# Attention biases of a streaming-encoder layer: A's made per group on chip, C's relative to the far keys

**Profiler page.** One profiled execution on the slowest core, in us unless ns is written; L12 is line 12 of the kernel. 1 busy time (PEld: TensorE's weight loads), 2 busy tenths in 40 slices (PEclk: granted clock), 3 DMA queues, 4 the chain that ended last, 5 costly groups with the idle time before them and its releaser, 6 DMA issues.

```text
span 3644.5 us, 33798 instructions
## 1 busy us (share of the span) xinstructions
PE 2448.8 (67%) x10840; PEld 1189.5 (33%) x10840; DVE 2235.2 (61%) x5446; ACT 764.5 (21%) x1750; POOL 1958.9 (54%) x2064
## 2 busy tenths in 40 slices
PE   8887688776777767757667766767654345445555
PEld 4644345443333444432223443432221111111111
DVE  2322876658556776685555776695556677667750
ACT  2431222232121312230122222230111101011001
POOL 0000354545455665655555665665557777666763
PEclk9888897878988887768888877778776667667668
DMA  7333899998999999999999999999999999999996
GB/s 236 117 108 137 321 384 345 358 358 312 405 405 404 388 400 367 394 371 404 408 406 400 397 394 375 395 371 404 408 396 409 409 409 409 409 409 409 409 409 237
DMA packets 427462, 1320.09 MB, mean 362 GB/s; under 512 B 54280, under 2 KB 75920, under 8 KB 425112
## 3 DMA queue, kind: packets, MB, share of 16 engines
q0 software_dynamic: 294912, 1073.87, 75.1%
q1 hardware_dynamic: 132376, 244.06, 18.3%
HBM read 1290.69 MB, written 32.60 MB: 363 GB/s over the span
## 4 chain that ended last, share of the span: by engine, by line
DMA 38%; PE 28%; DVE 16%; POOL 9%; issue 6%; ACT 2%; SPq 0%; DVEq 0%; POOLq 0%; ACTq 0%
DMA v_ring<-peer_v,idx_v 20%; PE ps L2076 7%; DMA u_ring<-peer_u,idx_u 7%; DVE u_ring L1635 6%; PE ps L1814 6%; DMA front<-peer_u,idx_u 6%; POOL u_ring L926 4%; POOL v_ring L940 3%; DMA front<-peer_v,idx_v 3%; PE ps L1933 3%; PE ps L2009 3%; DMA front<-c_bias_all 2%; PE ps L1998 2%; POOL front L940 1%; PE ps L2106 1%
## 5 line engine op out<-in xcount | busy, mean ns | idle before, releaser
L1635 DVE CUSTOM_DVE_ANT_0 u_ring<-u_ring,ps 128x1024 f32<-128x1024 f32 x884 | 1064.4, 1217 | 476.4 <-DMA u_ring<-peer_u,idx_u 464.0
L926 POOL DMA_INDIRECT u_ring<-peer_u,idx_u x884 | 843.4, 954 | 946.0 <-DVE dots L1635 378.5
L940 POOL DMA_INDIRECT v_ring<-peer_v,idx_v x848 | 809.1, 954 | 572.2 <-PE ps L2076 338.0
L2076 PE MATMUL ps<-v_ring,spread 128*32 128x512 f32 x3392 | 606.7, 850 | 652.4 <-DMA v_ring<-peer_v,idx_v 652.3
L1814 PE MATMUL ps<-front 128*128 128x512 f32 x1024 | 462.0, 608 | 2.1 <-ACT front L1177 2.1
L2076 PEld LDWEIGHTS ps<-v_ring,spread 128*32 128x32 f32 x3392 | 122.4, 136 | 949.0 <-issue 946.6
L2076 PE MATMUL ps<-front,spread 128*32 128x512 f32 x704 | 137.7, 922 | 222.9 <-DMA front<-peer_v,idx_v 222.9
L1814 PEld LDWEIGHTS ps<-front 128*128 128x128 f32 x1024 | 196.0, 195 | 273.7 <-issue 273.3
L1635 DVE CUSTOM_DVE_ANT_0 front<-front,ps 128x1024 f32<-128x1024 f32 x140 | 170.1, 1220 | 108.5 <-DMA front<-peer_u,idx_u 107.3
L2009 PE MATMUL ps<-front 128*128 128x512 f32 x512 | 234.4, 615 | 0.0
L940 POOL DMA_INDIRECT front<-peer_v,idx_v x176 | 168.6, 958 | 62.8 <-issue 49.7
(11 more groups left out here) (237 smaller groups left out, 3019.5 us busy)
## 6 DMA issues: line engine op xcount, KB each, us to landing
front<-w_in SPq DMA_DIRECT2D x76, 1024.0 KB, 11.7
front<-w_out SPq DMA_DIRECT2D x32, 1024.0 KB, 12.9
front<-peer_w_query SPq DMA_DIRECT2D x32, 1024.0 KB, 12.2
u_ring<-peer_u,idx_u POOLq DMA_INDIRECT x884
v_ring<-peer_v,idx_v POOLq DMA_INDIRECT x848, 11.9
front<-c_bias_all SPq DMA_DIRECT2D x32, 320.0 KB, 6.9
front<-x SPq DMA_DIRECT2D x16, 512.0 KB, 7.1
front<-cs_rows SPq DMA_DIRECT2D x8, 1024.0 KB, 8.1
```

What stands on the lines that cost most here:

```text
L926: nc.gpsimd.indirect_dma_start(row, None, io["peer_u"][0], bass.IndirectOffsetOnAxis(ap=k.idx_u[:, t % 2, j:j + 1], axis=0)).then_inc(here ...
L940: nc.gpsimd.indirect_dma_start(row, None, io["peer_v"][0], bass.IndirectOffsetOnAxis(ap=k.idx_v[:, m % 2, column:column + 1], axis=0)).the ...
L1635: nc.vector.tensor_tensor_reduce(out=row, in0=row, in1=k.un_ps, scale=1.0, scalar=0.0, op0=ALU.mult, op1=ALU.add, accum_out=k.dots[:, t % ...
L2076: last = mm(k.acc_ps[32 * j:32 * j + 32, half * 512:(half + 1) * 512], centres[:, at:at + 32], row[:, half * 512:(half + 1) * 512], start= ...
```

**Starting point.**

| what | value |
|---|---|
| median of 3 runs | 3631.8 us (3628.43 to 3638.65) |
| profiled execution: own time, span | 3646.23 us, 3644.5 us |
| TensorE busy | 2448.8 us (67%) |
| VectorE busy | 2235.2 us (61%) |
| GpSimd busy | 1958.9 us (54%) |
| ScalarE busy | 764.5 us (21%) |
| moved by DMA | 1320.09 MB, mean 362 GB/s |
| of it by the gathers' queue | 1073.87 MB, 75.1% of the DMA engines' time |
| of it by the queue of plain loads and stores | 244.06 MB, 18.3% |

**Computes.**

```python
# SEQ 1024, CHUNK 64, 8 heads in A, 8 in C; A sees 2 chunks, C 9 chunks
def band_distance(n_band):                      # i: query in its chunk, j: key in the band
    return i + (n_band - 1) * CHUNK - j
# A: softmax with sinks
bias = -slopes[:, :, None, None] * jnp.abs(band_distance(2))
# C: softmax without sinks
rel = jnp.clip(band_distance(9), -63, 256) + 63
bias = rel_bias[:, rel]                         # per head, 320 learned values
scores = einsum(q, kb) * HEAD_DIM ** -0.5 + bias
# then h += concat(y_a, y_b, y_c) @ w_out, and
h = h + peer_ffn(rmsnorm(h), ...)               # per token 8 x 16 experts: rows of peer_u and peer_v
```

**Change tried.** A's distances stay in SBUF as one table, `dist` (128x256, masked places set to 1e30), and ScalarE multiplies it by each head's slope at the start of each group; the table `a_bias_all` in HBM goes. For C the value of the far keys (distance 256 and more) is subtracted from each head's row, which leaves the softmax as it was; the two far tiles of keys then have bias 0 but for the mask, which VectorE writes per group, and only the 384 near columns go through HBM.

```diff
+C_NEAR = 3 * P
+C_FAR = C_KEYS - C_NEAR
...
+        self.dist = sb("dist", [P, 2 * P])
...
-        self.ext = in_yT(320, C_KEYS + P)[0:C_HEADS]
+        self.ext = in_yT(320, C_NEAR + P)[0:C_HEADS]
...
-        self.ext_rows = dram("ext_rows", (C_HEADS, C_KEYS + P))
-        self.skew = dram("skew", (C_HEADS, P * (C_KEYS + P)))
-        self.c_bias_all = dram("c_bias_all", (P, C_HEADS * C_KEYS))
-        self.a_bias_all = dram("a_bias_all", (P, A_HEADS * 2 * P))
+        self.ext_rows = dram("ext_rows", (C_HEADS, C_NEAR + P))
+        self.skew = dram("skew", (C_HEADS, P * (C_NEAR + P)))
+        self.c_bias_all = dram("c_bias_all", (P, C_HEADS * C_NEAR))
...
     def load_c_bias(g, i):
-        sp.dma_start(k.c_bias[:, i % 2, :], k.c_bias_all[:, i * C_KEYS:(i + 1) * C_KEYS]).then_inc(k.bias_in[i % 2], 16)
+        sp.dma_start(k.c_bias[:, i % 2, C_FAR:], k.c_bias_all[:, i * C_NEAR:(i + 1) * C_NEAR]).then_inc(k.bias_in[i % 2], 16)
...
-        sp.dma_start(every[0:CHUNK, :, C_KEYS - CHUNK:], masked[0:CHUNK]).then_inc(k.ext_out, 16)
-        sp.dma_start(every[CHUNK:P, :, 0:CHUNK], masked[CHUNK:P]).then_inc(k.ext_out, 16)
+        sp.dma_start(every[0:CHUNK, :, C_NEAR - CHUNK:], masked[0:CHUNK]).then_inc(k.ext_out, 16)
...
-            sp.dma_start(every[0:CHUNK, i, 0:C_KEYS - CHUNK], sheared[0:CHUNK, 0:C_KEYS - CHUNK]).then_inc(k.skew_cut, 16)
-            sp.dma_start(every[CHUNK:P, i, CHUNK:], sheared[CHUNK:P, CHUNK:C_KEYS]).then_inc(k.skew_cut, 16)
+            sp.dma_start(every[0:CHUNK, i, 0:C_NEAR - CHUNK], sheared[0:CHUNK, 0:C_NEAR - CHUNK]).then_inc(k.skew_cut, 16)
+            sp.dma_start(every[CHUNK:P, i, :], sheared[CHUNK:P, 0:C_NEAR]).then_inc(k.skew_cut, 16)
...
-    def load_a_bias(g):
-        filled(("q_s", g * GT - 1, QUERY_UNITS - 1))
-        sp.wait_ge(k.a_bias_out, 16)
-        sp.dma_start(k.a_bias.rearrange("p h n -> p (h n)"), k.a_bias_all).then_inc(k.a_bias_in, 16)
...
-        elif step == ("p", 0, "cv", 1):
-            sp.wait_ge(k.a_dist, 2)
-            sp.dma_start(k.a_bias_all, k.a_bias.rearrange("p h n -> p (h n)")).then_inc(k.a_bias_out, 16)
...
-        elif kind == "n1" and at[0]:
-            load_a_bias(at[0])
...
+    def a_bias(g):
+
+        if g == 0:
+            act.wait_ge(k.a_dist, 2)
+        else:
+            b = k.bank["q_s", g * GT - 1, QUERY_UNITS - 1]
+            act.wait_ge(k.filled[b.place], b.n + 1)
+        for i in range(A_HEADS):
+            slope = float(np.float32(2.0 ** (-8.0 * (i + 1) / A_HEADS)))
+            act_fn(k.a_bias[:, i, :], k.dist[:], ACT.Copy, scale=-slope).then_inc(k.a_bias_full, 1)
...
     def z(t, u):
         _, ps, copied_ = filled(("z", t, u))
-        if t < GT:
-            act.wait_ge(k.a_bias_out, 16)
...
             n1(*at)
+            a_bias(*at)
...
+        ts(k.ext, k.ext, k.head_row[:, REL_SIZE - 1:REL_SIZE], None, ALU.subtract).then_inc(k.ext_made, 1)
...
-        for i in reversed(range(A_HEADS)):
-            slope = float(np.float32(2.0 ** (-8.0 * (i + 1) / A_HEADS)))
-            chain.link(ts(k.a_bias[:, i, :], k.a_bias[:, 0, :], -slope, None, ALU.mult))
...
+        chain.link(nc.vector.memset(early[:, 2 * P - CHUNK:2 * P], -NEG))
+        chain.link(nc.vector.memset(early[:, 0:CHUNK], -NEG))
+        nc.vector.memset(late[:, 0:2 * CHUNK], -NEG).then_inc(k.a_dist, 1)
...
+    def far_bias(g, i):
+
+        dve.wait_ge(k.xn_full, GT * (g + 1))
+        far = k.c_bias[:, i, 0:C_FAR]
+        chain.link(nc.vector.memset(far, 0.0))
+        nc.vector.memset(far[CHUNK:P, 0:CHUNK], NEG).then_inc(k.far_made, 1)
+
     def c_s(g, half, no):
         b, ps, copied_ = filled(("c_s", g, half, no))
+        if half == 0 and no == 0:
+            dve.wait_ge(k.far_made, 2 * (g + 1))
...
+        elif kind == "c_bias":
+            far_bias(*at)
```

More of the change, by code:

```diff
@@ L604, in __init__ @@
         (self.mix_in, self.gains_in, self.rows_in, self.taps_in, self.sub_in, self.row_in, self.consts_made, self.a_dist, self.ext_made,
-         self.ext_out, self.skew_out, self.skew_cut, self.a_bias_out, self.a_bias_in, self.sub_out, self.sub_here, self.rows_ready,
+         self.ext_out, self.skew_out, self.skew_cut, self.far_made, self.a_bias_full, self.sub_out, self.sub_here, self.rows_ready,
          self.qk_ready, self.zeroed, self.steps_made, self.row_gain_in, self.act_link, self.dve_link, self.w_free, self.n1_root,
@@ L615, in __init__ @@
             "mix_in gains_in rows_in taps_in sub_in row_in consts_made a_dist ext_made "
-            "ext_out skew_out skew_cut a_bias_out a_bias_in sub_out sub_here rows_ready "
+            "ext_out skew_out skew_cut far_made a_bias_full sub_out sub_here rows_ready "
             "qk_ready zeroed steps_made row_gain_in act_link dve_link w_free n1_root "
@@ L659, in sync_program @@
     rows = lambda ap, t: ap[t * P:(t + 1) * P, :]
-    pitch = C_KEYS + P
+    pitch = C_NEAR + P
     every = k.c_bias_all.rearrange("q (h m) -> q h m", h=C_HEADS)
@@ L719, in keep_bias_rows @@
     def keep_bias_rows():
-        sp.wait_ge(k.ext_made, 3)
+        sp.wait_ge(k.ext_made, 2)
         sp.dma_start(k.ext_rows, k.ext).then_inc(k.ext_out, 16)
         masked = k.neg.rearrange("q (h m) -> q h m", h=C_HEADS)
-        sp.dma_start(every[0:CHUNK, :, C_KEYS - CHUNK:], masked[0:CHUNK]).then_inc(k.ext_out, 16)
-        sp.dma_start(every[CHUNK:P, :, 0:CHUNK], masked[CHUNK:P]).then_inc(k.ext_out, 16)
+        sp.dma_start(every[0:CHUNK, :, C_NEAR - CHUNK:], masked[0:CHUNK]).then_inc(k.ext_out, 16)
     def repeat_bias_rows():
-        sp.wait_ge(k.ext_out, 48)
+        sp.wait_ge(k.ext_out, 32)
         sp.dma_start(k.skew.rearrange("h (q m) -> h q m", q=P), k.ext_rows.unsqueeze(1).broadcast_to([C_HEADS, P, pitch])).then_inc(k.skew_out, 16)
@@ L896, in gpsimd_program @@
     fill.link(nc.gpsimd.memset(k.ones[:], 1.0))
-    nc.gpsimd.iota(k.a_bias[:, 0, :], pattern=[[-1, 2 * P]], base=P, channel_multiplier=1,
+    nc.gpsimd.iota(k.dist[:], pattern=[[-1, 2 * P]], base=P, channel_multiplier=1,
                    allow_small_or_imprecise_dtypes=True).then_inc(k.a_dist, 1)
@@ L1344, in make_c_bias @@
         dve.wait_ge(k.row_in, 16)
-        far = C_KEYS - 1 - REL_PAST
-        nc.vector.tensor_copy(k.ext[:, far:far + REL_SIZE], k.head_row[:, ::-1]).then_inc(k.ext_made, 1)
+        far = P - 1
+        chain.link(nc.vector.tensor_copy(k.ext[:, far:far + REL_SIZE], k.head_row[:, ::-1]))
         chain.link(ts(k.ext[:, 0:far], k.head_row[:, REL_SIZE - 1:REL_SIZE].broadcast_to([C_HEADS, far]), 1.0, None, ALU.mult))
-        rest = C_KEYS + P - far - REL_SIZE
-        ts(k.ext[:, far + REL_SIZE:], k.head_row[:, 0:1].broadcast_to([C_HEADS, rest]), 1.0, None, ALU.mult).then_inc(k.ext_made, 1)
+        rest = C_NEAR + P - far - REL_SIZE
+        chain.link(ts(k.ext[:, far + REL_SIZE:], k.head_row[:, 0:1].broadcast_to([C_HEADS, rest]), 1.0, None, ALU.mult))
+        ts(k.ext, k.ext, k.head_row[:, REL_SIZE - 1:REL_SIZE], None, ALU.subtract).then_inc(k.ext_made, 1)
     def make_a_bias():
         dve.wait_ge(k.a_dist, 1)
-        chain.link(ts(k.a_bias[:, 1, :], k.a_bias[:, 0, :], -1.0, None, ALU.mult))
-        chain.link(tt(k.a_bias[:, 0, :], k.a_bias[:, 0, :], k.a_bias[:, 1, :], ALU.max))
-        for i in reversed(range(A_HEADS)):
-            slope = float(np.float32(2.0 ** (-8.0 * (i + 1) / A_HEADS)))
-            chain.link(ts(k.a_bias[:, i, :], k.a_bias[:, 0, :], -slope, None, ALU.mult))
[L1358 to L1361, removed]
+        chain.link(ts(k.a_bias[:, 1, :], k.dist[:], -1.0, None, ALU.mult))
+        chain.link(tt(k.dist[:], k.dist[:], k.a_bias[:, 1, :], ALU.max))
+        early, late = k.dist[0:CHUNK], k.dist[CHUNK:P]
+        chain.link(nc.vector.memset(early[:, 2 * P - CHUNK:2 * P], -NEG))
+        chain.link(nc.vector.memset(early[:, 0:CHUNK], -NEG))
+        nc.vector.memset(late[:, 0:2 * CHUNK], -NEG).then_inc(k.a_dist, 1)
     def scale_gains():
@@ L1409, in a_s @@
         if o == 0:
[L1410 to L1413, removed]
+            dve.wait_ge(k.ext_out, 32)
+        if lt == 0 and p == 0:
+            dve.wait_ge(k.a_bias_full, A_HEADS * (g + 1))
         n = min(t + 1, 2) * P
```

**Estimate beforehand.** The prediction took the 16 DMA engines as the bound from about 400 us on, TensorE's projections before; 16.3 + 3.0 = 19.3 us off 3631.8 gave 3612.5, predicted as 3613 us, range 3599 to 3628.

**Effect.** Change in run time: -0.33%.

| | before | after |
|---|---|---|
| median of 20 runs | 3637.08 us (3628.43 to 3650.01) | 3624.62 us (3620.61 to 3630.17) |
| ratio | 1 | 0.9967, 95% interval 0.9960 to 0.9973 |
| profiled execution | 3646.23 us | 3625.24 us |
| moved by DMA | 1320.09 MB | 1309.60 MB |

The change makes the kernel faster by 0.33%, or 12.0 us (9.8 to 14.5). The forecast was 18.8 us, from a median of 3631.8 us to 3613. That median was of 3 runs; 20 runs put the kernel before 5.3 us higher, at 3637.08. The traced execution of before lies 9 us above its median and that of after at its median, so the 21 us between the two traces overstate the gain; a sum over a trace (bytes, packets' time) is steadier than its span.

A forecast was written before the change was run, and what follows sets the result against it.

The forecast's parts named there:

- a byte taken away is time: From about 400 us on, the 16 DMA engines bind, so fewer bytes mean less time, as long as the gathers move up.
- The step that failed: Stages from about 400 us: 6.3 MB less for C's and A's bias loads, at 385 GB/s, gives 16.3 us.
- The second term: Chain of waits ahead of 400 us: first C bias load falls from 7.57 to about 4.5 us, giving 3.0 us.
- The hope for a little more: Behind the stall for C's bias, a shorter load would soften the DMA share's dip to 0.79; no gain in us given.
- What was added showed no cost: Per group, eight ScalarE copies of 0.27 us, 2.2 us in all, and VectorE's small fills should stay off the path.
- The way to no gain that the forecast named as the strongest: Front's TensorE, VectorE, ScalarE chain paces gathers; freed transfer time stays empty, ScalarE adds 2.2 us per group: 3638 us.

**Why the forecast had the right direction and was too large.**

**The main cause of the gain is DMA time.** The forecast was 18.8 us, the gain 12.0 (9.8 to 14.5). The change took 16.7 us of transfers per DMA engine out of the stage in which experts are gathered while groups 1 to 3 of the layer's tiles are worked (499.1 to 482.4 us for all packets other than the gathers', from the first gather on), and about two thirds of that came back as run time. With the same bytes put back as copies that nobody waits for, and everything else of the change kept, the kernel took 3635.49 us beside 3635.59 us of the kernel before. The claim that a byte taken away is time there held, and so did the computed 16.3 us as DMA time; that all of it comes off the run did not. Of the 11.6 us between the 3613 us that were forecast and the 3624.62 measured, 5.3 are the base: the forecast started from a median of 3 runs, 3631.8 us, and 20 runs gave 3637.08.

The Trainium skill says in "DMA: Bandwidth & Descriptors", section "Issuing engines are not separate DMA queues", that transfers run on the same 16 engines and interleave, whichever engine started them. The runs agree: copies issued by SyncE behind the last group delayed GpSimd's gathers by 28.0 us for 28.0 us of DMA time.

**The step that failed: 6.3 MB at the stage's mean rate "are worth 16.3 us".** It took DMA time and run time as one to one. They were one to one where little but gathers is left, behind the last group: twelve copies of 1 MB from HBM to HBM that nobody waits for, added to the changed kernel there, cost 30.2 us (22 to 38) of time for some 29 of DMA time. Among the groups the same copies cost 21.1 us for 28.7, the bytes put back 10.5 for 16.5, and the change itself, without the 1.1 us by which its trace leads at the first gather, gave 10.9 where the sum had 16.3 (DMA time 16.7). Three measurements from 0.64 to 0.74 say that a quarter to a third of a transfer's time among the groups is not on the path, although the DMA share reads 0.95 to 1.02 there. The two halves of the change, each built alone, gave less still (3.6 and 4.7 us for some 8.5 each), with intervals too wide to set them apart from these. A share of 0.99, its mean over that stage, is not full: with gathers alone it reads 1.03. Counted packet by packet, the changed kernel falls short of 16 packets in flight by 74.7 us per engine over that stage, and by 0.0 with gathers alone, so gaps are there. A stretch of 20 us behind the wait for C's bias is one such gap, with a share of 0.79 before and 0.74 after. That the transfers fall into those gaps is the likely reason, but it is not shown: the shortfall was 68.2 us with the twelve copies among the groups, and 65.8 with them behind, where this stage had no more to move than in the changed kernel.

**The second term: 3.0 us from the first load of C's bias, by scaling its 7.57 us with its size.** It measured 0.4 us (7.18). The load goes out 1 us behind two loads of weights of 1 MB each on the same queue. C loads of group 0 with nothing right in front show the size's own worth: 2.9 to 3.2 us with 320 KB, 2.3 to 2.4 with 192 KB, so most of the 7.18 us is not the load's own. The Trainium skill says in "DMA: Bandwidth & Descriptors", section "Queues, rings and completion order", that on each DMA engine the descriptors of one queue are consumed in order. The trace agrees, with 7.2 us behind 2 MB and 2.3 without.

The front did get ahead, by a way that the forecast had no term for. C's first load went out at 149.0 us instead of 152.8. With A's half of the change alone it was 148.9 us, with C's half alone 152.7, so the lead is A's. VectorE no longer makes A's biases at the very start, and TensorE's first matmul came at 11.37 us instead of 11.74. TensorE's clock rose to 2.4 GHz at 15.4 us instead of 19.9, and the first 32 matmuls of the projections took 7.14 us instead of 8.87. Most of this lead was lost again, in good part to the clock (last section): the first gather came at 380.7 us instead of 381.8, 1.1 us sooner and not 3.0.

**The hope for a little more, from a softer stall, came to next to nothing.** A shorter load of C's bias was to soften the dip of the DMA share behind VectorE's wait for it. The dip stayed. The wait went from 47.4 to 44.3 us, over five waits; the first loads of groups 1 to 3 took 17.8 to 19.2 us from issue, where they had taken 17.4 to 19.1. The stall was the bigger prize, and its handle is the time of issue, not the size: with the first two loads of each group issued ahead of the weights, and not a byte less, the kernel took 3599.75 us, some 24 us below the changed one, with one wait of 5.9 us left and a share of 1.03 where the dip was.

**What was added showed no cost, as forecast, though it was sized too small.** ScalarE's copies took 0.40 us each, 3.2 us per group, not 0.27 and 2.2. The 0.27 us was a piece of the chain of waits, which holds only the part of an instruction that lies on the chain; the view of that same line gives 0.36 to 0.37 us for the whole copy of 128x256. The view of the added copies' line names no one who waited for them. A's half alone, which has them, fell short of its bytes about as much as C's half alone, which has not (3.6 and 4.7 us, each for some 8.5 us of DMA time, with intervals of 4 and 3 us to either side); a cost below that would not be seen.

**The way to no gain that the forecast named as the strongest** had the freed DMA time stay empty and ScalarE's copies on the path, at 3638 us. About a third of the freed DMA time brought no run time, two thirds did; nothing shows the copies on the path.

**What to carry to other kernels.**

A mean DMA share near one bounds what a byte is worth, it doesn't fix it: add a known amount of unwaited copies to the stage in question and read the slope before a sum is built on it. A small load's time from issue to landing can be mostly what moves beside it or ahead of it (here 7.2 us behind 2 MB, 14 to 23 us among the gathers, 2.3 alone), so scale only that of a load with a free way; the stall for such a load was shortened by issuing it sooner. And look at what the issuing engine waits for ahead of the load, not only at the queue. Take the base from as many runs as the gain needs: between 3 runs and 20 it moved by 5.3 us, nearly half of this one.

**What the runs showed of the hardware.**

A head start on TensorE was in good part lost to its clock. At about 190 us the changed kernel was 4.3 us ahead; its next projection of 16 matmuls took 9.71 us, where it had taken 8.14. The windows over its first part, before and after (the third number from the right is the granted clock):

```profile
195.34:199.40 4.06, 4.06 (x8) 1.89 (x8) 0.45 (x3) 0.49 (x2) 0.00 (x0) 0.75 0.50 188
```

```profile
191.05:196.00 4.95, 4.95 (x7) 2.18 (x7) 0.45 (x3) 0.49 (x2) 0.00 (x0) 0.50 0.32 116
```

In both traces the clock goes to and fro between 0.5 and 1.0 here (1.2 and 2.4 GHz), and TensorE had waited 1.7 us for ScalarE just before. The rise to 2.4 GHz came at 197.4 us before and at 196.3 after: 1.1 us sooner, though the work came 4.3 us sooner, so the first 5 us of the projection ran at 1.2 GHz throughout. That and a second projection (9.51 for 8.33 us) gave 2.8 us of the 4.3 back.

In the stage with gathers alone one core kept 409 GB/s for 725 us, with rows of 4 KB at 166 ns a packet.
